# A hybrid decoder layer on eight cores: step streams merged by how late the engines are, the feed-forward shifted by half a stage, full contraction depth, and small vector work moved to GpSimd

## The chip, the cores and the metric

One Trainium2 chip, all 8 cores; each core computes two of the sixteen batch rows and none talks to another. The metric is the device time of the slowest core in microseconds (us). The program is one launch.

## The reference, cut to what matters

```python
def reference(x, ln1_w, w_in, ..., w_up, w_down):      # x: 16 x 2048 x 1024, float32
    xn = rms_norm(x, ln1_w)
    nq, nkc, nvc, nks, nvs, nkw, nvw, ngate, rq, rk, rv, rg = split(xn @ w_in)   # 1024 -> 2840
    o_nsa = nsa_mixer(...)     # 8 query heads, 2 key groups, head width 64; three branches, gated and summed:
                               #   c: compressed keys (127), s: 8 best blocks of 64 keys, w: window of 256 keys
    o_ret = retention_mixer(...)   # 4 heads, decaying state, chunks of 128, group norm, swish gate silu(rg)
    h = x + concat[o_nsa, o_ret] @ w_out
    return h + square(relu(rms_norm(h) @ w_up)) @ w_down       # 1024 -> 4096 -> 1024
```

Queries and keys of the attention are normalized, then rotated (`x * cos + rotated(x) * sin`); those of the retention are rotated only.

## The kernel before, in words

A core walks over 8 chunks of 512 tokens (4 per batch row). A chunk passes three stages: `dense_proj` (layer norm already done; eleven 128-row projections with their rotations, values, gates, key compression), attention with retention, and `dense_ffn` (output projection, second layer norm, up and down projections). In iteration `it` of `whole()` (L457 on) the attention of chunk `it`, the feed-forward of chunk `it-1` and the projections of chunk `it+1` run side by side, so there are ten iterations from -1 to 8; the first has projections alone, the last feed-forward alone.

All of it is a list of steps in one order, written by a planner. Each stage yields a stream of (cost, step) pairs, and `merged` (L439) always takes the next step of the stream of which the smallest share of its cost is done. The costs are PE microseconds alone: a step that is only DVE or ACT work costs 0. A `("gap", x)` holds a stream back by a share of its own cost. `after` names a few steps that must have been emitted first. The retention's 28 small steps per chunk are threaded into the attention stream, over its first 55%.

**Every engine executes its part of every step in that one order** (`order()`), so whatever an engine waits for holds all later steps of that engine. PE writes to three rings of PSUM banks: "S" (3 banks: scores, retention), "P" (2: accumulators of the attention), "F" (3: all dense work); a bank is free again when ACT or DVE has read it (`evac`). `relu_t` has two buffers: PE up projection, ACT relu into `relu_t`, POOL square into `actT`, PE down projection.

Places that the change and the prediction touch:
- **Rotation** (`rot`, DVE, L1086 to L1148): `ru = q*cos` (L1095), `rw = rotated*sin` out of PSUM (L1097), `rw = ru+rw` (L1105), then two 64-row multiplications by the norm (L1140) or by the decay (L1112). 11 per chunk, one buffer `rw`.
- **Branch** (`branch`, DVE, L1216 to L1258): reciprocal of the denominator, gate, scaled output out of PSUM (L1239, L1247), and for the branches w and s the sum with what is there (L1257 into `o_nsa`, L1253 into `mrow`). 24 per chunk.
- **Retention's last step** (`ret` 6, DVE): normalize (L1327), multiply by the gate into `mrow` (L1334).
- **Swish gate** (`rg`, `rgx`, `rg2`, `rg3`): ACT exp and copy (L957, L961), DVE `xw*retw` (L1157), POOL `ge+1` (L1440), ACT ln and exp (L966, L968), POOL product (L1448).
- **Scores** (L659 to L695): a c or w score multiplies with 96 or 64 rows of the 128 (`depth`), an s score with all 128, since rows 96 to 127 of `QT` hold the block mask that `maskT` writes (ACT, L994). Small matmuls with `tri` (L685, L689) add the causal masks.
- **Probability-value products** (`pv`, L717) follow their score two pieces later (`LAG`).
- The layer norms: ACT square sum and `rstd` (L860 to L866), DVE `rows` (L1072), PE transposes (L534), DVE `T8x`/`T8h` (L1083).
- Weights come through five buffers `WS`: for the first use of a kind POOL loads and casts them (L1376 on) and SP writes them back as bf16 to `wcache`; from then on SP loads them from there (L1481). A load is issued at the step `wfree` of the buffer's former weights, and waits for their last matmul.

## Time and profile before

| | us |
|---|---|
| median of 3 runs (lowest, highest) | 2244.38 (2239.96, 2251.67) |
| the profiled execution | 2245.07 |
| its span, slowest core (other cores) | 2244.0 (2224.0 to 2240.8) |
| PE busy | 1900.7 (85%) |
| DVE / ACT / POOL busy | 1129.1 / 1055.6 / 439.5 (50 / 47 / 20%) |
| share of the last-ending chain: PE / DVE / issue / DMA / ACT | 65 / 13 / 10 / 4 / 4% |

The profile takes one execution on the slowest core. A row of the groups of instructions gives line, engine, operation, what is written and read, its shape and count, then busy time in all and mean duration in ns, then the idle time of that engine just before and what ended it. PE's busy time is of overlapping matmuls, so the time that one takes from the stream is read from the distance of starts, not from its duration. In the tables of stretches PEclk is TensorE's granted clock as a share of 2.4 GHz; there are two levels, 2.4 and 1.2 GHz.

### The profile page before, as it was taken

The page shows a single profiled execution, that of the slowest core. Times are in us where ns is not written, and L with a number is a line of the kernel's source. Part 1 is how long each engine was busy: PE and PEld are TensorE (multiplying, and loading weights), DVE is VectorE, ACT ScalarE, POOL GpSimd, SP SyncE. Part 2 cuts the span into 40 slices and gives each one's busy share as a digit, 9 for nine tenths or more (in the row PEclk, how much of TensorE's full clock was granted, in tenths as well). Part 3 has the DMA queues.
Part 4 walks back from the last instruction along what each step waited for, and adds up shares of the span by engine and source line. Part 5 has one row for each costly group of instructions (what it writes and reads, how often), then busy time and mean ns, then how long its engine had stood idle before and what let it go on. Part 6 is the DMA issues. An engine that isn't in the chain of part 4 may idle for free.

```text
span 2244.0 us, 44732 instructions; the slowest of 8 cores (2224.0 to 2244.0 us)
## 1 busy us (share of the span) xinstructions
PE 1900.7 (85%) x13527; PEld 987.1 (44%) x13776; DVE 1129.1 (50%) x2647; ACT 1055.6 (47%) x2113; POOL 439.5 (20%) x421
## 2 busy tenths in 40 slices
PE   3656678789898987979869898988889898899799
PEld 2223344334453544535435344544445454455444
DVE  4557654464646346463365736655464735342311
ACT  3344554345553555535644355444555355546311
POOL 2210202123020220202202130122302021122022
PEclk9878889899998998989989999999999899899999
DMA  9967459778442252423425236322524224222442
GB/s 154 132 153 161 88 150 175 170 182 205 154 170 85 105 181 82 157 74 113 165 83 189 95 124 198 144 102 76 197 94 178 86 108 157 89 95 96 149 149 95
DMA packets 91042, 300.67 MB, mean 134 GB/s; under 512 B 10528, under 2 KB 50496, under 8 KB 66112
## 3 DMA queue, kind: packets, MB, share of 16 engines
q1 hardware_dynamic: 46224, 261.87, 33.1%
q0 software_dynamic: 44592, 35.93, 12.2%
q8 instruction: 125, 2.05, 0.4%
q14 instruction: 101, 0.83, 0.1%
HBM read 290.13 MB, written 43.57 MB: 149 GB/s over the span
## 4 chain that ended last, share of the span: by engine, by line
PE 65%; DVE 13%; issue 10%; DMA 4%; ACT 4%; POOL 2%; DVEq 1%; another core or an unknown queue 0%; ACTq 0%; POOLq 0%; SPq 0%
PE pb L813 17%; PE pb L829 17%; PE pb L677 6%; PE pb L796 5%; PE pb L552 5%; PE pb L606 4%; PE pb L717 4%; DMA sb_WS<-w_down 2%; PE pb L534 2%; DVE sb_rw L1097 1%; DVE sb_rw L1105 1%; DVE sb_rows L1072 1%; PE pb L685 1%; ACT sb_PT L986 1%; DMA sb_WS<-w_in 1%
## 5 line engine op out<-in xcount | busy, mean ns | idle before, releaser
L986 ACT ACTIVATE sb_PT<-pb 128x512 bf16<-128x512 f32 (+2 forms) x832 | 453.7, 575 | 374.9 <-PE pb L717 155.5
L813 PE MATMUL pb<-sb_T8h,sb_WS 128*128 128x512 bf16 x1983 | 484.7, 387 | 37.5 <-DVE sb_T8h L1083 23.0
L829 PE MATMUL pb<-sb_WS,sb_actT 128*128 128x512 bf16 x1989 | 482.3, 385 | 17.7 <-DMA sb_WS<-w_down 10.6
L1463 POOL TENSOR_TENSOR sb_actT<-sb_relu_t 128x512 bf16<-128x512 f32 x256 | 270.7, 1058 | 1008.2 <-ACT sb_relu_t L1019 1008.0
L1360 DVE TENSOR_TENSOR sb_xh<-sb_xh,pb 128x512 f32<-128x512 f32 x256 | 175.9, 687 | 448.2 <-PE pb L829 436.7
L1019 ACT ACTIVATE sb_relu_t<-pb 128x512 f32<-128x512 f32 x256 | 152.8, 597 | 336.7 <-PE pb L813 327.0
L813 PEld LDWEIGHTS pb<-sb_T8h,sb_WS 128*128 128x128 bf16 x2048 | 194.6, 99 | 243.9 <-issue 52.8
L829 PEld LDWEIGHTS pb<-sb_WS,sb_actT 128*128 128x128 bf16 x2048 | 194.7, 99 | 223.7 <-issue 33.8
L552 PE MATMUL pb<-sb_T8x,sb_WS 128*128 128x512 bf16 x677 | 186.9, 422 | 50.4 <-DVE sb_vcmpT L1199 11.2
L677 PE MATMUL pb<-sb_QT,sb_ksT 128*128 128x512 bf16 (+3 forms) x594 | 192.6, 350 | 4.0 <-ACT sb_QT L994 1.4
L717 PEld LDWEIGHTS pb<-sb_vs_aug,sb_PT 128*128 128x128 bf16 x2176 | 132.8, 99 | 119.6 <-issue 38.1
L717 PE MATMUL pb<-sb_vs_aug,sb_PT 128*128 128x65 bf16 x2176 | 161.4, 195 | 26.5 <-ACT sb_PT L986 22.3
L534 PE MATMUL pb<-sb_ident,sb_rows 128*128 128x128 bf16 x512 | 48.1, 250 | 117.9 <-DVE sb_rows L1072 107.3
L552 PEld LDWEIGHTS pb<-sb_T8x,sb_WS 128*128 128x128 bf16 x704 | 69.2, 104 | 145.7 <-issue 91.5
L606 PE MATMUL pb<-sb_WS,sb_T8x 128*128 128x512 bf16 x499 | 117.6, 379 | 10.4 <-DVE sb_rw L1097 9.8
L796 PE MATMUL pb<-sb_WS,sb_mT 128*128 128x512 bf16 x496 | 117.0, 389 | 2.9 <-ACT sb_mT L875 2.0
L685 PE MATMUL pb<-sb_tri,sb_ident 128*128 128x128 bf16 x512 | 98.6, 226 | 2.7 <-ACT sb_PT L986 2.3
L1232 DVE RECIPROCAL sb_rdi<-pb 128x4 f32<-128x4 f32 x128 | 22.7, 177 | 155.0 <-PE pb L717 154.5
L1455 POOL CAST sb_state_bf<-sb_state 128x256 bf16<-128x256 f32 x32 | 14.0, 438 | 410.8 <-DVE sb_state L1309 406.1
L534 PEld LDWEIGHTS pb<-sb_ident,sb_rows 128*128 128x128 bf16 x512 | 37.3, 112 | 127.3 <-issue 126.8
L1348 DVE TENSOR_TENSOR sb_xh<-sb_xr,pb 128x512 f32<-128x512 f32 x64 | 43.9, 688 | 85.9 <-PE pb L796 85.7
L886 ACT ACTIVATE sb_sqb<-pb 128x512 bf16<-128x512 f32 x56 | 33.4, 596 | 96.3 <-PE pb L552 96.1
(178 smaller groups left out, 2578.8 us busy)
## 6 DMA issues: line engine op xcount, KB each, us to landing
sb_WS<-wcache SPq DMA_DIRECT2D x168, 1024.0 KB, 5.4
sb_xr<-x SPq DMA_DIRECT2D x64, 512.0 KB, 4.7
wcache<-sb_WS SPq DMA_DIRECT2D x25, 1024.0 KB, 10.3
out<-sb_xh SPq DMA_DIRECT2D x32, 512.0 KB, 7.3
sb_WS<-w_in POOLq DMA_DIRECT2D x10, 1024.0 KB, 19.0
sb_WS<-w_up POOLq DMA_DIRECT2D x8, 1024.0 KB, 15.5
sb_WS<-w_down POOLq DMA_DIRECT2D x8, 1024.0 KB, 14.8
sb_WS<-wcache SPq DMA_DIRECT2D x6, 560.0 KB, 5.0
```

The costliest lines, as they stand in the source:

```text
L534: mm = pe.transpose(bankh[b][:, kc * 128:(kc + 1) * 128], src[:, kc * 128:(kc + 1) * 128], ident)
L552: mm = pe.matmul(bank[b], w[:, kc, TCOL[name]:TCOL[name] + 128], T8["x"][:, kc, :], start=kc == 0, stop=kc == 7, skip_group_check=True)
L606: mm = pe.matmul(bank[b], T8["x"][:, kc, t * 128:(t + 1) * 128], w[:, kc, :], start=kc == 0, stop=kc == 7, skip_group_check=True)
L677: mm = pe.matmul(bank[b][:, col:col + hi - lo], kmat[0:depth, g, at_ * 128:(at_ + 1) * 128], q[0:depth, lo:hi], start=i == 0, stop=stage = ...
L717: mm = pe.matmul(o3[:, qs, :], pt[:, c0:c0 + 128], v, start=opening, stop=last, skip_group_check=True)
L796: mm = pe.matmul(bank[b], mT[t % 2][:, kc, :], w[:, kc, :], start=kc == 0, stop=kc == 7, skip_group_check=True)
L813: mm = pe.matmul(bank[b], w[:, kc, fs * 128:(fs + 1) * 128], T8["h"][:, kc, :], start=kc == 0, stop=kc == 7, skip_group_check=True)
L829: mm = pe.matmul(bank[b], actT[:, i, t * 128:(t + 1) * 128], w[:, i, :], start=i == 0, stop=i == 7, skip_group_check=True)
L986: act.activation(PT[slot][:, lo:hi], bank[b][:, lo:hi], AF.Exp, scale=0.125).then_inc(*up("act_exp"))
L1019: act.activation(relu_t[fs % 2], bank[b], AF.Relu).then_inc(*up("act_up"))
L1360: dve.tensor_tensor(dst, dst, bank[b], ALU.add).then_inc(*up("dve_res"))
L1463: pool.tensor_tensor(actT[:, i, :], relu_t[fs % 2], relu_t[fs % 2], ALU.mult).then_inc(*up("pool_up"))
```

## The change

- **Merging.** Every step has three costs (PE, DVE, ACT). A stream advances by PE + 0.4 DVE + 0.2 ACT. `merged` keeps a planned PE clock and, for DVE and ACT, how late each is against it; a step which would take one of them beyond 3 us is moved back by four times the excess. A gap now is absolute: the stream's next step waits until the planned clock has moved by the gap and by the larger lateness. The retention is a stream of its own.
- **Feed-forward shifted.** The last half of the down projections (`D30`, `D31`: 8 of 32 `down` steps and the stores) goes to the head of the next iteration's feed-forward stream, ahead of the transposes of the new chunk.
- **Full contraction.** c and w scores multiply all 128 rows; the unused rows of `kwT`, `kcmpT` and `QT` are zeroed at the start. Since w scores now read the mask rows of `QT`, `maskT` comes after all w scores of the group, behind a `flush(0)` and ahead of a gap of 2 us.
- **To POOL:** the sums of the branches w and s (with two buffers `otmp`); the last multiplication of eight of the eleven rotations for rows 0 to 63 (two buffers `rw`), DVE keeps rows 64 to 127; the retention's gate multiplication; `xw*retw`. `ge` has one buffer in place of two.

```diff
@@ attention(n)
                     if a[-1]:
-                        out.append((0.0, ("branch",) + a[:4]))
+                        out.append(("branch",) + a[:4])
...
-                        if a[3] == "w" and a[2] == 2:
-                            out.append((0.25, ("maskT", n, a[1])))
...
                             flush(LAG)
+                    if stage == "w":
+                        flush(0)
+                        out.append(("maskT", n, g))
+                        out.append(("gap", 2.0))
             flush(0)
-            todo = [(0.3 if p < 4 else 0.0, ("ret", n, s, p)) for s in range(4) for p in range(7)]
-            every = max(1, int(len(out) * 0.55) // len(todo))
...
+            return out
+
+        def retention(n):
+            return [("ret", n, s, p) for s in range(4) for p in range(7)]
@@ new costs (PE, DVE, ACT)
+        COST = {
+            "T": (0.43, 1.22, 0.0), "ln": (0.0, 0.0, 1.75), "lnr": (0.0, 0.75, 0.0), "wout": (3.42, 1.4, 0.0),
+            "up": (1.71, 0.0, 0.6), "down": (1.71, 0.7, 0.0), "vc": (1.71, 0.0, 1.6), "kvg": (1.2, 0.0, 0.8),
...
+            if kind == "rot":
+                return 0.22, {"kc": 4.5, "rk0": 2.1, "rk1": 2.1}.get(TASKS[st[2]], 2.75), 0.0
@@ merged(streams, past)
+                    while place[i] < len(s) and s[place[i]][0] == "gap":
+                        held[i] = clock + s[place[i]][1] + max(late)
+                        place[i] += 1
...
+                    pe_, *rest = cost_of(st)
+                    rank = done[i] / full[i] * span + (1e3 if held[i] > clock else 0.0)
+                    for q in range(2):
+                        rank += 4.0 * max(0.0, late[q] + rest[q] - pe_ - 3.0)
...
+                clock += pe_
+                late = [max(0.0, late[q] + rest[q] - pe_) for q in range(2)]
@@ whole()
                     streams.append(attention(it))
+                    streams.append(retention(it))
+                ffn = []
+                if it >= 2:
+                    ffn += dense_ffn(it - 2)[1]
                 if it >= 1:
-                    streams.append(dense_ffn(it - 1))
+                    ffn += dense_ffn(it - 1)[0]
+                if it == NT:
+                    ffn += dense_ffn(it - 1)[1]
+                streams.append(ffn)
@@ pe: score
-                    depth = {"c": 96, "w": 64, "s": 128}[stage]
...
-                        mm = pe.matmul(bank[b][:, col:col + hi - lo], kmat[0:depth, g, at_ * 128:(at_ + 1) * 128],
-                                       q[0:depth, lo:hi],
+                        mm = pe.matmul(bank[b][:, col:col + hi - lo], kmat[:, g, at_ * 128:(at_ + 1) * 128],
+                                       q[:, lo:hi],
@@ act: maskT
                     act.wait_ge(*ready)
+                    act.wait_ge(*tok["scored", "w", n, g])
@@ pool: new parts of steps
+                elif kind == "branch" and st[4] != "c":
...
+                    pool.wait_ge(*tok["o_c", r])
+                    pool.wait_ge(*tok["otmp", r % 2])
...
+                        pool.tensor_tensor(mrow[:, :, hq * 64:(hq + 1) * 64], dst, otmp[r % 2],
+                                           ALU.add).then_inc(*up("pool_mix"))
...
+                        pool.tensor_tensor(dst, dst, otmp[r % 2], ALU.add).then_inc(*up("pool_mix"))
...
+                elif kind == "rot" and TASKS[st[2]] not in ("kc", "rk0", "rk1"):
...
+                    low = rw[j % 2][0:64, :]
+                    pool.wait_ge(*tok["rsum", n, j])
...
+                        pool.tensor_tensor(dst, low, rs[j % 2][0:64, :], ALU.mult).then_inc(*up("pool_rope"))
...
                 elif kind == "rgx":
                     _, n, t = st
-                    pool.wait_ge(*tok["ge", n, t])
-                    pool.tensor_scalar(ge[t % 2], ge[t % 2], 1.0, 1e18, ALU.add, ALU.min).then_inc(*up("pool_proj"))
+                    pool.wait_ge(*tok["xr_g", n, t])
+                    pool.tensor_tensor(xw, xw, retw, ALU.mult).then_inc(*up("pool_proj"))
+                    tok["xw", n, t] = at("pool_proj")
+                    pool.tensor_scalar(ge, ge, 1.0, 1e18, ALU.add, ALU.min).then_inc(*up("pool_proj"))
...
+                elif kind == "ret" and st[3] == 6:
...
+                    pool.wait_ge(*tok["yn", n, s])
+                    pool.wait_ge(*tok["rgw", n, s])
...
+                    pool.tensor_tensor(mrow[:, s, 512:1024].rearrange("p (h v) -> p h v", h=4), ysb,
+                                       rgw[:, s, :].rearrange("p (h v) -> p h v", h=4),
+                                       ALU.mult).then_inc(*up("pool_ret"))
```

DVE waits in turn for `otmp_read` and `rw_low` before it writes those buffers again, PE for `roped_low` beside `roped`. Three memsets of DVE at the start are added or widened (`kwT`, `QT`, `kcmpT`).

## Rows read from the trace of the kernel before

**Rows 1.** The page, part 1 (span and busy time of the engines).
```profile
span 2244.0 us, 44732 instructions; the slowest of 8 cores (2224.0 to 2244.0 us)
PE 1900.7 (85%) x13527; PEld 987.1 (44%) x13776; DVE 1129.1 (50%) x2647; ACT 1055.6 (47%) x2113; POOL 439.5 (20%) x421
```
**Rows 2.** The list of cores: the slowest core's span and mean granted clock.
```profile
core 0: 2244.0 us, clock 0.935
```
**Rows 3.** Stretches by iteration: length, PE, PEld, DVE, ACT, POOL busy, PEclk, DMA, GB/s.
```profile
0.00:135.40 135.40, 62.39 (x436) 33.15 (x441) 63.76 (x105) 49.43 (x105) 38.56 (x44) 0.85 0.96 146
135.40:280.20 144.80, 97.98 (x784) 55.95 (x793) 101.39 (x281) 75.04 (x164) 21.45 (x20) 0.82 0.55 129
...
825.80:1113.20 287.40, 252.56 (x1934) 133.56 (x1968) 140.14 (x330) 156.87 (x312) 48.74 (x46) 0.95 0.33 118
...
1358.80:1616.90 258.10, 228.09 (x1619) 117.48 (x1648) 142.64 (x330) 124.22 (x248) 49.98 (x46) 0.95 0.38 135
...
2095.30:2244.00 148.70, 131.09 (x628) 60.85 (x639) 35.77 (x49) 29.46 (x52) 33.31 (x32) 0.97 0.35 128
```
**Rows 4.** Waits of PE, longest first: us in total, times, longest.
```profile
PE pb L534 <- DVE sb_rows L1072: 107.3, 42, 12.1
PE pb L717 <- ACT sb_PT L986: 25.1, 25, 2.9
PE pb L813 <- DVE sb_T8h L1083: 23.0, 8, 6.7
...
PE pb L606 <- DVE sb_rw L1097: 9.8, 6, 1.7
```
**Rows 5.** Waits of PE in the last stretch alone, 2095.3 to 2244 us.
```profile
PE pb L534 <- DVE sb_rows L1072: 8.0, 4, 2.2
```
**Rows 6.** Timeline of PE around a score of the w branch: start, duration, line.
```profile
1000.82 0.28 PE L717 MATMUL pb<-sb_vw_aug,sb_PT 128*128 128x65 bf16 x4
1001.04 0.39 PE L677 MATMUL pb<-sb_QT,sb_kwT 64*128 64x256 bf16 x2
1001.36 0.23 PE L689 MATMUL pb<-sb_tri,sb_ident 128*128 128x128 bf16 x1
```
**Rows 7.** The same around a score of the s branch.
```profile
1608.31 0.28 PE L717 MATMUL pb<-sb_vs_aug,sb_PT 128*128 128x65 bf16 x4
1608.43 0.38 PE L677 MATMUL pb<-sb_QT,sb_ksT 128*128 128x384 bf16 x2
1608.65 0.28 PE L685 MATMUL pb<-sb_tri,sb_ident 128*128 128x128 bf16 x2
```
**Rows 8.** Groups of instructions that the change touches.
```profile
L1463 POOL TENSOR_TENSOR sb_actT<-sb_relu_t 128x512 bf16<-128x512 f32 x256 | 270.7, 1058 | 1008.2 <-ACT sb_relu_t L1019 1008.0
...
L677 PE MATMUL pb<-sb_QT,sb_kwT 64*128 64x384 bf16 (+1 forms) x352 | 74.8, 287 | 0.9 <-DVE sb_T8h L1083 0.4 <-issue 0.4
...
L1105 DVE TENSOR_TENSOR sb_rw<-sb_ru,sb_rw 128x512 f32<-128x512 f32 x72 | 55.2, 766 | 7.9 <-DVE sb_rw L1097 0.5
...
L1140 DVE TENSOR_TENSOR sb_QT<-sb_rw,sb_rs 64x512 bf16<-64x512 f32 x64 | 43.8, 685 | 8.1 <-DVE sb_rw L1105 7.7
L1448 POOL TENSOR_TENSOR sb_rgw<-sb_xw,sb_ge 128x512 bf16<-128x512 f32 x32 | 40.7, 1271 | 79.4 <-ACT sb_ge L968 69.7 <-ACT sb_rv L949 9.6
...
L1253 DVE TENSOR_TENSOR sb_mrow<-sb_o_nsa,sb_otmp 128x256 bf16<-128x256 f32 x64 | 32.6, 510 | 7.1 <-DVE sb_otmp L1247 1.2
L1257 DVE TENSOR_TENSOR sb_o_nsa<-sb_o_nsa,sb_otmp 128x256 f32<-128x256 f32 x64 | 31.8, 497 | 6.7
...
L1334 DVE TENSOR_TENSOR sb_mrow<-sb_ysb,sb_rgw 128x512 bf16<-128x512 f32 x32 | 22.9, 716 | 7.4 <-DVE sb_ysb L1327 7.0 <-PE pb L534 0.5
```
**Rows 9.** Durations of one line: ns min/median/max (out of SBUF; out of PSUM; POOL).
```profile
L1105 DVE TENSOR_TENSOR sb_rw<-sb_ru,sb_rw x72: 692/693/1524, 39.9 to 1792.0; 128x512 f32<-128x512 f32 x72
...
L1097 DVE TENSOR_TENSOR sb_rw<-pb,sb_sin x88: 676/684/692, 39.1 to 1810.8; 128x512 f32<-128x512 f32 x88
...
L1440 POOL TENSOR_SCALAR sb_ge<-sb_ge x32: 1911/1920/2751, 103.4 to 1865.0; 128x512 f32<-128x512 f32 x32
```

More of the change, by code:

```diff
@@ L439, in merged @@
         def merged(streams, past):
-            paid = [sum(c for c, _ in s if c != "gap") for s in streams]
-            total = sum(paid)
-            streams = [[(st * p / total, None) if c == "gap" else (c, st) for c, st in s] for s, p in zip(streams, paid)]
-            full = [sum(c for c, _ in s) for s in streams]
+            weight = [[0.0 if st[0] == "gap" else sum(f * c for f, c in zip((1.0, 0.4, 0.2), cost_of(st))) for st in s]
+                      for s in streams]
+            full = [max(sum(w), 1e-9) for w in weight]
+            span = sum(full)
             done = [0.0] * len(streams)
             place = [0] * len(streams)
+            held = [0.0] * len(streams)
+            clock = 0.0
+            late = [0.0, 0.0]
             while any(place[i] < len(s) for i, s in enumerate(streams)):
```

246 lines of the change are left out of this document (146 added, 100 removed), and 3 rows, old and new, of the table COST.

## The prediction

> **What bounds the kernel now.** I read the page's first part, then the stretches by iteration, then PE's waits, then the timeline where PE waits. PE is busy 1900.7 of 2244.0 us, the next engine 50% [rows 1]: PE is the bound, and two things lengthen its part. It stands idle for 343 us, and it runs at the lower of its two clock levels for a share of the time: the mean clock of 0.935 [rows 2] means 2 x 0.065 = 13%, 292 us at 1.2 GHz. The stretches [rows 3] place both. The first iteration is idle for 73 us at clock 0.85 with the DMA 96% busy: weights set its pace, and the change moves no weight there. The last, feed-forward alone, is idle for 18 us. So 252 us of idleness lie in the eight iterations between, some 20 to 47 us in each; from iteration 1 on PE is 84 to 92% busy and DVE about half (in iteration 0, without feed-forward, DVE is busy for 101 of 145 us and PE for 98). What ends the idleness is mostly DVE [rows 4]: 107 us in 42 waits for `sb_rows`, 23 for `sb_T8h`, then small ones for banks and tiles behind rotations. The 25 lines of that view which name DVE add up to 235 us in 127 waits; the same view cut to the first stretch gives 43 of them, and to the last one 11 (8 of these for `sb_rows` [rows 5]), so 181 us lie between. DVE isn't short of time there; it is late, because the planner costed its work at zero and put rotations (four or five operations of 0.7 us) and branches next to each other.
>
> **Full contraction.** Four products of 65 columns ahead of a w score take 1001.04 - 1000.82 = 0.22 us, ahead of an s score 0.12; the 512 columns of the w score take 0.32 us until the next line starts, those of the s score 0.22 [rows 6, 7]. So a change of depth costs PE 0.1 us on the way in and 0.1 on the way out. The 352 narrow matmuls [rows 8] stand in 8 x 8 x 3 = 192 pieces: 192 x 0.2 = 38 us of PE's own time. The c scores (96 rows) show no such step in the timeline and I give them nothing. PE is the bound most of the time, so I take four fifths: **-30** (0 to -38). The Trainium skill says otherwise ("TensorE: Matmul & The Clock Gate", Why this matters for your kernels): a matmul of 32 rows takes as long as one of 128, so depth is free. By that rule the term would be 0. The rows differ, and I follow them. The added memsets cost nothing: they run at the very start, in a stretch in which DVE is busy for 64 of 135 us [rows 3] and x and the weights are still on their way.
>
> **Work taken from DVE.** Branch sums 32.6 + 31.8, gate multiplication 22.9, the product for `xw` the same once more (same shape) [rows 8]; of the rotations one half each of 64 at the 0.69 us of the `QT` row, 44. Sum 154 us, so DVE falls from 1129 to about 975. A rotation is 0.7 us shorter of about 3 on DVE. None of this lies on the path by its busy time; it counts through lateness.
>
> **Work given to POOL.** A two-input operation on 512 elements takes 1271 ns there against 716 on DVE [rows 8]; its half for 256 elements I estimate at 0.7 us. 64 half rotations x 1.27 (time goes by columns, not rows, as on DVE: L1140 on 64 rows takes 685 ns, L1105 on 128 rows 693 [rows 8, 9]) = 81, 128 sums x 0.7 = 90, 32 x 1.27 twice = 81: +252 us, POOL at 692 us or 31%. What hides it is POOL's idleness (1008 us ahead of the squares alone [rows 8]); the price if that cover fails is the third rival's.
>
> **Order.** The wait for `sb_rows` exists because `ln`, `lnr` and the transposes follow one another in the stream with costs near zero. Now each advances its stream, gaps are true microseconds, and a rotation isn't put where DVE is 3 us late. It will not take everything: the first transpose of the second norm has still no gap behind its `lnr`, and in the last iteration nothing can be put between: its four waits stay [rows 5]. I take half of the 181 us: **-90** (0, if the order only shifts the waits, to -150). With the idleness part of the low clock goes: outside the first stretch (clock 0.85: 41 of its 135 us) 251 us run at 1.2 GHz; if a third of that goes, and PE works in 0.6 of it at half speed, 84 x 0.6 x 0.5 = **-25** (0 to -60).
>
> **Feed-forward shifted.** The 8 `down` steps are the same work elsewhere: 14 us less in iteration 1, 14 more in iteration 8. They cover the wait for the last branch at each start; that wait is small today. **0** (+5 to -10).
>
> **What the change adds.** (a) `flush(0)` before `maskT`, 16 times: PE waits for the exponentials just issued, 1.0 us each by 25.1/25 [rows 4], unless other streams stand between: **+8** (0 to 16). ACT's new wait is none, since PE has passed these scores. (b) The swish chain: POOL now waits for the copy and multiplies first, so `ge` comes 0.6 (ACT's copy, estimated as long as one of its passes over 512 columns) + 1.3 = 1.9 us later, 32 times. ACT waits for it at L966, and the exponentials of the scores, which fill PV and ring "S", are queued behind. The next step of that stream is a 1.7 us matmul group away and two other streams share PE, so I take **+10** (0 to 60). (c) POOL's queue: weight loads by POOL in iterations -1 to 1 now stand behind rotations and sums that wait for DVE, a few us each: **+5** (0 to 20). (d) `rot` from 7 on and `rv` of the next chunk must follow the last state update of this one. That update used to come at 55% of the attention, now at 25/28 of an evenly spread stream; the projections stall in the plan and then come in a lump with their gaps: **+10** (0 to 40). (e) The port that DVE and POOL share: `L1105`, with both inputs in SBUF, has a median of 693 ns and a maximum of 1524; `L1097`, with one input in PSUM, never exceeds 692 [rows 9]. Operations of the first kind wait for POOL. L1105 averages 766 ns [rows 8], so 0.073 x 72 = 5 us are lost there, and some 350 such operations lose about 25; with POOL half as busy again on fewer such operations, about +10 on DVE, **+5** on the path (0 to 15). The Trainium skill has this as a rule ("SBUF — State Buffer", on the shared port pair): a lock held for a whole instruction, the loser fully blocked. The trace agrees, and the rule speaks against moving work to POOL.
>
> **Sum.** -30 - 90 - 25 + 8 + 10 + 5 + 10 + 5 = -107. From the profiled execution of 2245.1 us: 2138; it stands 0.7 us above the median of the runs. Forecast **2138 us** (-4.7%), own range 2090 to 2195.
>
> **Rivals.**
> *The order shifts the waits* (chance 0.17). For it: in the last stretch, with DVE and ACT nearly free, PE still waits 2 us for each `sb_rows` [rows 5]; part of what it waits for is the norm's own latency, which no order of steps shortens. Only the contraction and some DVE relief count: -30 - 15 + 33 = -12, that is 2195 to 2240, centre 2230.
> *The planner does better* (0.13). Against it: the costs are fixed numbers while the clock varies. The waits fall by four fifths, low clock with them: -38 - 145 - 45 + 15 = -213, 2030 to 2090.
> *POOL becomes the link* (0.12), the slower side. POOL executes in order. A sum or a half rotation whose DVE part is late holds the square behind it; `relu_t` has two buffers, so ACT stops at L1019 one or two squares later, and with it all exponentials, and then PE. Price: 192 such operations (128 sums, 64 halves) x 1 us, three quarters of them beside a feed-forward, = +144, against which only -30 and half of -115 stand: +57, about 2300. It decides when ACT's wait for POOL at L1019, now 5 us in all, passes 100. Against it: a rotation's excess over 3 us is penalized, and two up groups give 3.4 us of slack.
> *Depth is free* (0.05, within the forecast's share): the two steps of 0.1 us in [rows 6] have another cause, such as the new weights' first use, and stay; then the sum is 2245 - 77 = 2168, inside the forecast's range. It is the case of the skill's rule above.
> *The change doesn't do what it says* (below 0.02): depth is a plain slice and the steps are emitted as listed, so no.
>
> **How the numbers follow.** Forecast 0.58, the others 0.17, 0.13, 0.12. For 8 in 10 the range keeps the forecast's whole, most of the weak case and a good part of the strong one, also the ends of (b) and (d): 2065 to 2235. About 0.5% (11 us) is what a measurement of this kernel can tell from no change. Faster by more than that (under 2233): 0.58 + 0.13 + two thirds of 0.17 = 0.82; within: 0.07; slower: 0.11.
>
> **What would show it.** Contraction: L677 with `kwT` reads 128 rows, and the next line starts 0.22 us after it. Order: waits for `sb_rows` under 75 us (40 of today's stand in the first and last stretch), PE's idleness near 250, clock about 0.95. DVE near 980 us, POOL near 690, no new line above 10 us among PE's waits that names POOL or ACT `sb_QT`. ACT's wait at L966 up to 40 us. The forecast is wrong if PE's busy time does not fall, if ACT waits for POOL over 100 us, or if waits only change their names.

## The result: 7.5% slower, and the profile after

The changed kernel takes **2416.13 us** (median of 4 runs), against 2247.17 us for the kernel before in the same comparison: a ratio of 1.0747 [1.0703, 1.0790], +169 us. I had forecast 2138 us, in a range from 2065 to 2235. Some executions of these kernels are slower, at a lower clock on one die; the ratios leave them out and the medians do not, so a median can stand above its ratio (most of all in e16, whose undisturbed runs average 2197.5). The profiled execution of the changed kernel has a span of 2409.3 us on its slowest core.

The page of the changed kernel, part 1 (span and busy time of the engines; [rows 1] before):

```profile
span 2409.3 us, 45491 instructions; the slowest of 8 cores (2390.1 to 2409.3 us)
PE 1921.5 (80%) x13539; PEld 1020.3 (42%) x13776; DVE 1012.1 (42%) x2393; ACT 1041.5 (43%) x2113; POOL 723.1 (30%) x677
```

The work has moved as it was meant to: DVE is 117 us down, POOL 284 us up. But PE's idle time has grown from 343 to 488 us, and its busy time from 1901 to 1922 although it has less to do. The list of cores says why the second:

```profile
core 6: 2409.3 us, clock 0.920
```

0.920 means 2 x 0.080 x 2409 = 385 us at 1.2 GHz, where before it was 292 [rows 2]. So the span grew by 145 us of idleness and by 21 us of PE's own work, which the lower clock stretches by more than the contraction shortens it.

Both counts need care: on two of the eight cores of each profile, these two among them, some 240 of the 13776 matmul records are missing (the count behind `x` is 13527 and 13539), and with them about 20 us of PE's busy time. The six cores with all records give, on average, 1919 us busy and 313 idle before, 1945 busy and 452 idle now. The growth is nearly the same, but some 20 of the 343 us of idleness that the prediction starts from were missing records.

The waits tell where PE stands idle. Waits of PE in the changed kernel (us in all, times, longest; [rows 4] before):

```profile
PE pb L582 <- DVE sb_rows L1127: 154.2, 42, 15.9
PE pb L765 <- ACT sb_PT L1038: 91.5, 98, 4.9
PE pb L818 <- POOL sb_mrow L1543: 36.9, 7, 6.5
PE pb L863 <- DVE sb_T8h L1138: 23.0, 8, 4.6
PE pb L654 <- DVE sb_rw L1154: 17.5, 10, 1.9
PE pb L725 <- ACT sb_PT L1038: 17.5, 19, 4.9
PE pb L818 <- POOL sb_state_bf L1552: 13.1, 1, 13.1
```

The wait for the normalized rows, which the new order was to halve, is 47 us longer, in 42 waits as before. The wait of the probability-value products for ACT's exponentials has gone from 25 us in 25 places to 91.5 in 98, with 17.5 more on the scores. Two waits that name POOL are new, 37 and 13 us. None of these engines is short of time: DVE is at 42%, ACT at 43%, POOL at 30%.

The timeline of PE shows its form. PE in the changed kernel from 1262 us on (start, duration, line; in brackets the idle time before it and what ended it):

```profile
1262.27 0.27 PE L818 MATMUL pb<-sb_rv,sb_innb 128*128 128x128 bf16 x1 [6.25 <-POOL sb_mrow L1543]
...
1264.17 0.59 PE L806 MATMUL pb<-sb_rqx,sb_rkT 128*128 128x128 bf16 x4 [0.25 <-ACT sb_ysb L1058]
1269.12 0.27 PE L818 MATMUL pb<-sb_rv,sb_innb 128*128 128x128 bf16 x1 [4.37 <-POOL sb_mrow L1543]
...
1270.35 1.06 PE L582 MATMUL pb<-sb_ident,sb_rows 128*128 128x128 bf16 x8
...
1274.19 0.38 PE L765 MATMUL pb<-sb_vs_aug,sb_PT 128*128 128x65 bf16 x4 [1.28 <-ACT sb_PT L1038]
...
1281.43 0.28 PE L765 MATMUL pb<-sb_vs_aug,sb_PT 128*128 128x65 bf16 x4 [1.08 <-ACT sb_PT L1038]
```

From one L818 to the next are 6.85 us, and PE is idle for 4.6 of them. The timeline of DVE over the same stretch shows what it waits for:

```profile
1263.88 0.61 DVE L1356 SCALAR_TENSOR_TENSOR sb_state<-sb_state,sb_gam,pb 128x128 f32<-128x128 f32 x2 [2.08 <-PE pb L829]
1264.40 0.86 DVE L1364 BATCH_NORM_STATS2 sb_bst<-sb_ysb 128x6 f32<-128x128 f32 x4
1265.37 0.38 DVE L1368 BATCH_NORM_AGGREGATE sb_mv<-sb_bst 128x2 f32<-128x6 f32 x4
1266.54 1.12 DVE L1374 TENSOR_SCALAR sb_ysb<-sb_ysb,sb_mv,sb_rsd 128x128 f32<-128x128 f32 x4 [0.80 <-ACT sb_rsd L1064]
1267.57 0.48 DVE L1334 TENSOR_TENSOR sb_kz<-pb,sb_zeta 128x128 bf16<-128x128 bf16 x2
1267.97 0.69 DVE L1343 TENSOR_TENSOR sb_innb<-pb,sb_dmatp 128x512 bf16<-128x512 f32 x1
```

The retention's sub-chunks follow one another with nothing between. DVE takes its steps in the one order, so it normalizes the last sub-chunk (with a turn through ACT in the middle) before it writes `kz` and `innb` of the next, and PE waits for `innb`. (Before, PE's waits for `innb` came to 9.4 us in all, in 5.) POOL's gate product for the last one runs beside `innb` and ends 0.4 us behind it, so the row names POOL; the profile puts a wait down to the last to end. Behind these lines comes a run of attention steps alone, which goes at the pace of ACT. In the table of stretches (columns as [rows 3]), the 40 us that hold all this have a clock of 0.72, the 60 us ahead of them 0.94:

```profile
1190.00:1250.00 60.00, 47.31 (x423) 29.21 (x427) 37.94 (x94) 24.99 (x60) 7.07 (x6) 0.94 0.48 158
1250.00:1290.00 40.00, 21.80 (x175) 13.95 (x177) 26.43 (x87) 21.14 (x45) 10.55 (x13) 0.72 0.20 81
```

From the step lists of the two kernels, without a run, I counted the longest unbroken run of steps of one stream in iterations 2 to 7 (numbered as in `whole()`, without the weight steps `wuse` and `wfree` and the stores; the expectations below call these iterations 2 to 6): before 10 of the attention, 1 of the retention, 4 of the feed-forward; changed 73, 13 and 16. The 73 stand in iteration 7; up to iteration 6 the longest run of the attention is 34, against 8 before.

Theory L (**lumps**): a gap sets `held = clock + gap + max(late)`, which keeps a stream back by far more than its 2 us when DVE or ACT is late. While it is held, whatever stream is free runs alone, however far ahead it is; once let go, the held stream is behind all others and is taken again and again until it has caught up. The planner's own state in iteration 4, which the timeline above shows, has both. The 13 retention steps come while the attention is held (4.2 us to go), the feed-forward too (1.6 us), and the projections wait by `after` for a step of the attention. Soon after, 34 attention steps come while the feed-forward is held (19.2 us to go). Then the feed-forward, at 27% of its steps' cost where the attention is at 63%, catches up in runs.

Rival P (**POOL**): the moved work makes results late, through a third engine. Rival M (**mask**): the new place of `maskT` and its `flush(0)` break the attention's pipeline. Rival S: the shifted feed-forward.

### The profile page after: what moved, and what is told of

The parts are those of the page before. It is cut to its first block, busy times and chain, and to the rows that moved or that the text cites. A ratio compares the mean times of both kernels' runs of the same rounds, so it can differ in the third digit from the quotient of the medians.

```text
span 2409.3 us, 45491 instructions; the slowest of 8 cores (2390.1 to 2409.3 us)
## 1 busy us (share of the span) xinstructions
PE 1921.5 (80%) x13539; PEld 1020.3 (42%) x13776; DVE 1012.1 (42%) x2393; ACT 1041.5 (43%) x2113; POOL 723.1 (30%) x677
## 4 chain that ended last, share of the span: by engine, by line
PE 61%; DVE 12%; issue 12%; ACT 8%; POOL 3%; DMA 3%; DVEq 1%; ACTq 0%; another core or an unknown queue 0%; POOLq 0%; SPq 0%
PE pb L879 18%; PE pb L863 18%; PE pb L725 5%; PE pb L600 4%; PE pb L846 4%; PE pb L765 4%; ACT sb_PT L1038 3%; PE pb L654 3%; DMA sb_xr<-x 2%; PE pb L582 2%; DVE sb_rows L1127 2%; ACT sb_rows L910 1%; DVE sb_rw L1154 1%; DVE sb_rw L1162 1%; DMA sb_WS<-wcache 1%
## 5 line engine op out<-in xcount | busy, mean ns | idle before, releaser
L1038 ACT ACTIVATE sb_PT<-pb 128x512 bf16<-128x512 f32 (+2 forms) x832 | 432.8, 578 | 218.5 <-PE pb L765 127.0
L863 PE MATMUL pb<-sb_T8h,sb_WS 128*128 128x512 bf16 x1999 | 473.4, 390 | 26.7 <-DVE sb_T8h L1138 23.0
L879 PE MATMUL pb<-sb_WS,sb_actT 128*128 128x512 bf16 x2000 | 467.4, 387 | 6.0 <-POOL sb_actT L1560 2.3
L863 PEld LDWEIGHTS pb<-sb_T8h,sb_WS 128*128 128x128 bf16 x2048 | 200.6, 100 | 262.9 <-issue 49.7
L879 PEld LDWEIGHTS pb<-sb_WS,sb_actT 128*128 128x128 bf16 x2048 | 200.6, 99 | 238.8 <-issue 22.3
L725 PE MATMUL pb<-sb_QT,sb_ksT 128*128 128x512 bf16 (+3 forms) x587 | 187.3, 351 | 9.9 <-ACT sb_PT L1038 6.4
L765 PEld LDWEIGHTS pb<-sb_vs_aug,sb_PT 128*128 128x128 bf16 x2176 | 121.2, 98 | 169.1 <-issue 129.6
L582 PE MATMUL pb<-sb_ident,sb_rows 128*128 128x128 bf16 x512 | 54.2, 271 | 155.5 <-DVE sb_rows L1127 154.2
L654 PE MATMUL pb<-sb_WS,sb_T8x 128*128 128x512 bf16 x503 | 121.3, 388 | 18.6 <-DVE sb_rw L1154 17.5
L1491 POOL TENSOR_TENSOR sb_o_nsa<-sb_o_nsa,sb_otmp 128x256 f32<-128x256 f32 x64 | 52.6, 822 | 232.2 <-DVE sb_otmp L1303 229.5
L1487 POOL TENSOR_TENSOR sb_mrow<-sb_o_nsa,sb_otmp 128x256 bf16<-128x256 f32 x64 | 46.4, 726 | 249.9 <-DVE sb_otmp L1303 249.4
```

The costliest lines, as they stand in the source:

```text
L582: mm = pe.transpose(bankh[b][:, kc * 128:(kc + 1) * 128], src[:, kc * 128:(kc + 1) * 128], ident)
L654: mm = pe.matmul(bank[b], T8["x"][:, kc, t * 128:(t + 1) * 128], w[:, kc, :], start=kc == 0, stop=kc == 7, skip_group_check=True)
L725: mm = pe.matmul(bank[b][:, col:col + hi - lo], kmat[:, g, at_ * 128:(at_ + 1) * 128], q[:, lo:hi], start=i == 0, stop=stage == "c", skip_ ...
L765: mm = pe.matmul(o3[:, qs, :], pt[:, c0:c0 + 128], v, start=opening, stop=last, skip_group_check=True)
L863: mm = pe.matmul(bank[b], w[:, kc, fs * 128:(fs + 1) * 128], T8["h"][:, kc, :], start=kc == 0, stop=kc == 7, skip_group_check=True)
L879: mm = pe.matmul(bank[b], actT[:, i, t * 128:(t + 1) * 128], w[:, i, :], start=i == 0, stop=i == 7, skip_group_check=True)
```

## Experiments

Every kernel here computes the full result. Medians are in us and ratios are to the kernel before on the same chip, with 95% intervals.

### One part at a time

**e1_contraction**: before, with full contraction and the new place of `maskT`, and the old planner.

```diff
-                        if a[3] == "w" and a[2] == 2:
-                            out.append((0.25, ("maskT", n, a[1])))
...
+                    if stage == "w":
+                        flush(0)
+                        out.append((0.25, ("maskT", n, g)))
...
-                        mm = pe.matmul(bank[b][:, col:col + hi - lo], kmat[0:depth, g, at_ * 128:(at_ + 1) * 128],
-                                       q[0:depth, lo:hi],
+                        mm = pe.matmul(bank[b][:, col:col + hi - lo], kmat[:, g, at_ * 128:(at_ + 1) * 128],
+                                       q[:, lo:hi],
```

> The kernel before, with full contraction alone: w and c scores multiply all 128 rows, the unused rows are zeroed, and maskT is emitted after all w scores of a group, behind a flush of the pending products (its place in the old planner's order moves by that and by nothing else). Theory A (a change of contraction depth costs PE 0.2 us per piece, 192 pieces, 38 us): 2205 to 2225. The rival by which depth is free: 2240 to 2255. In the trace of A the line after a w score of 512 columns starts 0.22 us after it.

**e2_oldplan**: all of the change but the planner and the shift (e1 with the work moved to POOL).

> The changed kernel body (full contraction, all of the work on POOL, two buffers otmp and rw, one ge) in the order of the old planner (old merged, no shift of the feed-forward, retention threaded in as before, maskT after the w scores). Theory 1 (the new order is what costs: streams that were blocked or held run in lumps when they are let go): 2195 to 2235, near the run with contraction alone. Theory 2 (POOL is the link: its queue holds ACT and PE): 2350 to 2410, near the changed kernel. A half-and-half result near 2300 would mean both.

**e3_planner**: the change without the work moved to POOL.

> The kernel body of before with full contraction, in the new planner's order with the shifted feed-forward, and no work moved to POOL. Theory 1 (order): 2370 to 2430, waits for sb_rows near 150 us and for sb_PT near 90 us as in the changed kernel. Theory 2 (POOL): 2180 to 2230. If both need each other (lumps hurt only since POOL stands in the chain), 2280 to 2340.

**e4_noshift**: the change without the shift.

```diff
-                    ffn += dense_ffn(it - 1)[0]
...
+                    streams.append(dense_ffn(it - 1)[0] + dense_ffn(it - 1)[1])
```

> The changed kernel without the shift of the feed-forward: all of chunk it-1's feed-forward in one stream of iteration it, everything else as changed. The shift puts 8 down steps ahead of the transposes of the mixed rows, for which the last retention steps and the s branches of the running chunk have to wait in the plan. If the shift makes the lumps: 2280 to 2340. If it is harmless or useful and gaps and the separate retention make them: 2400 to 2440 (the plan without it has the longer runs of attention steps, 101 in a row in place of 73).

| | median | ratio | PE / DVE / POOL busy |
|---|---|---|---|
| e1_contraction | 2241.01 | 0.9954 [0.9935, 0.9972] | 1887.5 / 1136.1 / 438.2 |
| e2_oldplan | 2256.44 | 1.0029 [1.0012, 1.0046] | 1894.6 / 1032.3 / 720.3 |
| e3_planner | 2395.07 | 1.0651 [1.0617, 1.0685] | 1939.9 / 1112.6 / 437.3 |
| e4_noshift | 2477.18 | 1.1014 [1.0982, 1.1045] | 1971.7 / 1019.5 / 722.5 |

All four of these profiles have all matmul records. For later comparisons, PE's busy and idle time and mean granted clock of more runs, each the average of the six cores whose profile has all 13776 (us):

| | PE busy | PE idle | clock |
|---|---|---|---|
| before | 1919 | 313 | 0.937 |
| e7_maskpos | 1924 | 325 | 0.936 |
| e1_contraction | 1884 | 348 | 0.939 |
| e8_shift | 1879 | 329 | 0.940 |
| e10_weights | 1866 | 301 | 0.952 |
| e3_planner | 1934 | 451 | 0.926 |
| e5_nolate | 1914 | 356 | 0.938 |
| changed | 1945 | 452 | 0.921 |

Planner and shift alone carry +6.5% (e3). Against e1 that is 154 us: in the table 103 us of idleness, and 50 us of PE's own work at a lower clock. The waits of PE in e3_planner show the retention's wait under its own name, no shorter than the row that names POOL's `sb_mrow` in the changed kernel (36.9 us):

```profile
PE pb L815 <- DVE sb_innb L1346: 54.3, 10, 7.8
```

POOL's work adds 15 us under the old planner (2256.4 - 2241.0) and 21 under the new (2416.1 - 2395.1), with more than 100 us of DVE's work gone each time: in these two orders rival P has about a tenth of the loss. Rival S falls: without the shift it is 61 us worse. Waits of PE in e4_noshift; the retention's wait has nearly doubled, from 36.9 us, with the lumps (the longest run of attention steps is 101 there, of the retention 23):

```profile
PE pb L576 <- DVE sb_rows L1121: 172.4, 49, 15.9
PE pb L812 <- POOL sb_mrow L1537: 65.5, 13, 6.5
```

### Inside the planner

**e5_nolate**: the change, with lateness taken out of the gaps.

```diff
-                        held[i] = clock + s[place[i]][1] + max(late)
+                        held[i] = clock + s[place[i]][1]
```

> The changed kernel with one term of the planner taken out: a gap holds a stream until the planned clock has moved by the gap, and no longer by the larger lateness of DVE and ACT besides. In the plan the longest run of attention steps in iterations 2 to 6 falls from 73 to 17, that of retention steps from 13 to 2. Theory G (the lateness inside the gaps holds streams for 5 to 30 us, and they then run in lumps): 2230 to 2300. Theory R (the separate retention stream and what must wait for it cost, with gaps or without): 2360 to 2420.

**e6_nogap**: the change, with the same line as `held[i] = clock`.

> The changed kernel with gaps of length zero (a gap ends at once; costs, weights, the penalty for lateness, the retention's stream and the shift stay). Theory G: near the run without lateness in its gaps, 2220 to 2300; by how much it is above it is what the true gaps are worth (transposes right behind their layer norm: up to 8 waits of 2 us in each of 8 iterations, so up to +60). Theory R: 2360 to 2420.

e5: 2277.17, 1.0138 [1.0104, 1.0172]; e6: 2265.59, 1.0087 [1.0063, 1.0110]. One term of one line is worth 2416.1 - 2277.2 = **139 us** of the 169; the gaps themselves about 12 more, with intervals that touch. The longest runs fall with it, from 73, 13 and 16 to 17, 2 and 10 (e5) and 14, 2 and 8 (e6). Waits of PE in e5_nolate:

```profile
PE pb L582 <- DVE sb_rows L1127: 118.8, 33, 15.9
PE pb L765 <- ACT sb_PT L1038: 86.1, 82, 4.0
```

PE's idleness is down by 96 us (452 to 356 in the table), and its busy time by 31, with the clock back at 0.938. The first line has lost 35 us. Both waits of the retention that named POOL are gone (36.9 and 13.1 us), and the one for `innb` is 2.1 us. The wait for `PT` hardly moved, so that one isn't of the long runs' making. Theory L holds for most of the loss, but not for that line.

### The mask's place, and the contraction's price

**e7_maskpos**: before, with `maskT` behind `flush(0)` at the end of the w scores, and nothing else (the first five changed lines of e1's diff).

> The kernel before with maskT emitted after all w scores behind a flush, as in the run with contraction alone, but scores as deep as before (96, 64 and 128 rows). It prices the move of maskT by itself. Theory A (contraction is worth 25 to 38 us and the move of maskT costs 15 to 28 of them): 2262 to 2278. Rival (contraction is worth the 10 us that the other run showed, and the move is free): 2245 to 2255.

2261.73, 1.0070 [1.0048, 1.0092]: moving `maskT` costs 16 us by itself (2261.7 against 2246, which is 2261.73/1.0070). Then full depth, with the memsets and ACT's wait that it needs, takes the kernel from 1.0070 to 0.9954, **26 us**. PE's busy time falls by more, from 1924 to 1884 us in the table at nearly the same clock, and 23 us of idleness come back. (The profiled cores alone would give 1913.1 and 1887.5; e7's lacks 248 matmul records.) The timeline of PE in e1_contraction around a w score, to be read against [rows 6]:

```profile
1000.96 0.28 PE L717 MATMUL pb<-sb_vw_aug,sb_PT 128*128 128x65 bf16 x4
1001.08 0.38 PE L677 MATMUL pb<-sb_QT,sb_kwT 128*128 128x256 bf16 x2
1001.30 0.22 PE L689 MATMUL pb<-sb_tri,sb_ident 128*128 128x128 bf16 x1
```

Four products of 65 columns now take 0.12 us ahead of the score, not 0.22, and its 512 columns 0.22, not 0.32. All pieces say so: on core 4 the median distance of starts from the last such product to the score is 125 ns in e7 and 29 in e1, from the score to its mask matmul 202 and 109. What moving the mask costs is a wait that wasn't there. Waits of PE in e1_contraction:

```profile
PE pb L535 <- DVE sb_rows L1075: 122.8, 43, 12.9
PE pb L717 <- ACT sb_PT L986: 31.4, 30, 3.4
...
PE pb L677 <- ACT sb_QT L995: 18.1, 15, 2.8
```

The s scores, next in the stream, now stand right behind the mask, and wait for ACT to write it (in e7 13.9 us in 12 waits; before 1.4). In the changed kernel, where a gap of 2 us follows the mask, the three waits of PE for `sb_QT` are 3.3 us in all: there this price is not paid in this form.

**e8_shift**: e1 with `maskT` ahead of the flush in place of behind it, and the shift, still in the old planner.

```diff
                     if stage == "w":
-                        flush(0)
                         out.append((0.25, ("maskT", n, g)))
+                        flush(0)
...
-                    streams.append(dense_ffn(it - 1))
+                    ffn += dense_ffn(it - 1)[0]
```

> The kernel before, old planner, with two parts of the change: full contraction, and the shift of the feed-forward by its last 8 down steps. maskT comes right after the last w score and ahead of the flush, so that four or five small products and a branch lie between it and the first s score. If the shift is worth something by itself (it was worth 61 us under the new planner): 2180 to 2215. If it only repaired the new planner's lumps: 2225 to 2240, the gain of contraction alone with up to 15 us more for the place of maskT.

**e13_place**: e8 without the shift.

> The run with the shift, without the shift: old planner, full contraction, maskT right after the last w score and ahead of the flush. Against the run with contraction alone (2241 us, maskT behind the flush) it prices the place of maskT, against the run with the shift (2219 us) the shift. If the shift is what helped: 2230 to 2242. If the place of maskT did: 2218 to 2225.

e8: 2219.4, 0.9873 [0.9850, 0.9897]; e13: 2225.4, 0.9899 [0.9877, 0.9921]. Against e1 at 0.9954, one line moved over another gives 0.55%, 12 us: the flushed products now stand between the mask and its readers, and the wait of the scores for `sb_QT` falls from 18.1 to 7.9 us. The shift's own 0.26% can't be told from nothing here.

### Does a planner that knows three engines help?

**e9_cleanplan**: e8's kernel body (nothing moved to POOL) and streams under the new planner with `held[i] = clock`, so with three costs, the penalty and the separate retention, without gaps.

> The kernel body of before with full contraction, in the new planner's order with gaps of length zero, maskT ahead of the flush, the shift, the penalty and the separate retention; nothing moved to POOL. Against the run with the shift (2219 us: old planner, same body) it shows what the rest of the new planner (weights of three engines, penalty beyond 3 us, retention as a stream) is worth. If ordering by lateness is useful once the gaps are gone: 2180 to 2210. If it is worth nothing: 2215 to 2230. If the late retention still costs: 2235 to 2260.

**e14_retin**: e9 with the retention threaded into the attention as before.

```diff
-                    streams.append(retention(it))
```

> The planner without gaps (2208 us), with the retention's steps threaded into the first 55% of the attention as before, no stream of their own. If the late retention holds the next chunk's rotations and makes lumps: 2175 to 2195. If it is harmless: 2203 to 2213.

**e15_nopenalty**: e14 without the penalty of lateness.

```diff
-                    for q in range(2):
-                        rank += 4.0 * max(0.0, late[q] + rest[q] - pe_ - 3.0)
```

> The same with the penalty for lateness taken out as well, so that only weights, gaps of length zero and the planned clock's bookkeeping are left. What stays between it and the old planner with three-engine weights (2179 us) is only the gaps. If the penalty helps: slower than the run before it by 10 us or more. If it hurts: faster by as much. If gaps matter little: within 10 us of 2179.

**e10_weights**: e8 with one line more in the old `merged`. A step counts PE + 0.4 DVE + 0.2 ACT by the change's `cost_of`; gaps stay shares of their stream, and there is no lateness at all.

```diff
+            streams = [[x if x[0] == "gap" else (sum(f * c for f, c in zip((1.0, 0.4, 0.2), cost_of(x[1]))), x[1])
+                        for x in s] for s in streams]
```

> The run with the shift (old planner, full contraction, shift), with one thing of the new planner in it: a stream advances by PE + 0.4 DVE + 0.2 ACT instead of PE alone; gaps stay shares of a stream, there is no penalty, the retention stays threaded in. If the costs of DVE and ACT space out the steps that make PE wait: 2185 to 2210, waits for sb_rows under 90 us. If they do nothing: 2215 to 2225.

**e16_weights2**: e10 with 0.8 and 0.4 in place of 0.4 and 0.2.

> The old planner with the shift, full contraction and the three-engine weights, with DVE's and ACT's weights doubled to 0.8 and 0.4. If the weights are the lever and 0.4/0.2 is too little: 2155 to 2175. If they are past their best: 2180 to 2200.

**e18_weights_noshift**: e10 without the shift.

> The fastest version so far without the shift of the feed-forward. If the shift is worth something with a good order too: ratio 0.973 to 0.985. If it only repaired the new planner's holds: 0.966 to 0.971.

| | median | ratio |
|---|---|---|
| e9_cleanplan | 2208.27 | 0.9794 [0.9759, 0.9829] |
| e14_retin | 2194.71 | 0.9762 [0.9736, 0.9789] |
| e15_nopenalty | 2190.61 | 0.9744 [0.9716, 0.9771] |
| e10_weights | 2178.92 | **0.9680** [0.9655, 0.9706] |
| e16_weights2 | 2211.22 | 0.9784 [0.9753, 0.9814] |
| e18_weights_noshift | 2202.30 | 0.9792 [0.9771, 0.9813] |

e10 is the fastest of all, 3.2% under the kernel before and 1.9% under e8, which differs from it in the step costs alone. So costing DVE and ACT is right, and it is the simple part of the new planner that carries it: the penalty is worth nothing (e15 to e14), the separate retention nothing that the intervals tell (e14 to e9). What is left between e15 and e10 is how gaps count, as nothing or as shares of their stream: the shares are worth 0.64%, 14 us, with intervals just apart. Doubled weights lose half of what the weights gained over e8 (e16). The shift, lost in the noise under the old costs, is worth 1.1% under the new (e18: 0.9792 against 0.9680). The page and PE's waits of e10_weights:

```profile
span 2176.7 us, 44999 instructions; the slowest of 8 cores (2157.6 to 2176.7 us)
PE 1870.6 (86%) x13776; PEld 992.0 (46%) x13776; DVE 1114.9 (51%) x2649; ACT 1044.6 (48%) x2113; POOL 437.7 (20%) x421
...
PE pb L579 <- DVE sb_rows L1119: 100.6, 35, 12.9
PE pb L761 <- ACT sb_PT L1030: 24.1, 25, 4.1
```

The list of cores shows a clock of 0.951 for this one, 213 us at 1.2 GHz where before there were 292. In the table PE's idleness is 28 us less than in e8, and 12 less than before; its busy time is 14 less than in e8, at the higher clock, and 53 less than before, of which 35 came with the contraction (e1). The wait for `sb_rows` has hardly changed from [rows 4]: no order tried here removed it.

### POOL's work, under orders that are sound

**e11_poolall**: e8 and all of the work moved to POOL. **e12_poolnorot**: e11 with the rotations back on DVE. **e17_weights_pool**: e10 and all of POOL's work.

```diff
+                        pool.tensor_tensor(dst, dst, otmp[r % 2], ALU.add).then_inc(*up("pool_mix"))
...
+                        pool.tensor_tensor(dst, low, rs[j % 2][0:64, :], ALU.mult).then_inc(*up("pool_rope"))
```

> The run with the shift, with all of the change's work on POOL (branch sums, half rotations, retention's gate, xw). If POOL's work costs by its queue and its slow half rotations as it did under the old planner without the shift (15 us more than contraction alone): 2230 to 2240. If it is free: 2212 to 2225.

> The same as the run with all of the work on POOL, but the rotations stay wholly on DVE (64 half rotations that take POOL 1.78 us each, against the 1.27 us of a product on all 128 partitions). If these are the dear part, since a query's last rows then come 1.1 us later than from DVE and hold squares and state copies behind them: within 5 us of the run with the shift. If the sums and the gate cost: near the run with all.

> The fastest version so far (old planner, three-engine weights, shift, full contraction; 2179 us, ratio 0.968) with all of the change's work on POOL. If DVE's relief helps once the order is right: ratio 0.955 to 0.963. If POOL's work is bought with later results whatever the order: 0.970 to 0.978.

e11: 2228.0, 0.9893 [0.9844, 0.9942], beside 0.9873 for e8. e12: 2224.68, 0.9878 [0.9851, 0.9905]. e17: 2187.64, 0.9722 [0.9690, 0.9753], beside 0.9680 for e10. Some 100 us less work on DVE (1114.9 us in e10, 1018.0 in e17) buys nothing in either order, nor in that of e2, where it cost 15 us. By the ratios each of these three is on the slower side, by 1 to 9 us, with intervals that overlap.

## Why the prediction was wrong, point by point

**Order (-90) with its clock (-25): the step that failed.** I read the waits as lateness of engines that the planner didn't know, and took it that a planner which knows them removes half. The premise was right in kind: e10 adds nothing but those costs to e8, and they are worth 1.9%, some 41 us. But I read `merged` as what it was to do and not as what it does when a stream is let go. Two lines of the diff were enough to see it: the gap adds `max(late)`, and the stream taken is the one furthest behind. What is held comes in a lump, and meanwhile what is not held runs alone. The count of unbroken runs, which needs no chip, gives 73 steps in place of 10. Undoing the one term gave back 139 us (e5). In place of -115, planner and shift cost +154 (e3 against e1: 2395.1 - 2241.0): about 103 us of idleness where I had -90, and about 50 us of clock where I had -25.

**(d), the late retention, +10 (0 to 40).** I named the lump there, but only for the projections behind the retention, and at a fourteenth of what one term of the planner turned out to cost. That the retention itself turns serial, at 6.85 us a sub-chunk, I didn't see: 37 us of waits in the changed kernel, 54 in e3, where the kernel before had 9.4. Its lumps were a part of the planner's, not a term beside it.

**Rivals.** "The order shifts the waits" had the right sign of doubt with the wrong end: I let an order be worth 0 at worst. None of my cases gave an order a cost, and the slower side was left to POOL alone. "POOL becomes the link" decides at 100 us of ACT's wait at the relu. The waits of ACT in the changed kernel show it refuted, with 13.4 us there and 86 for all that names POOL:

```profile
ACT sb_ge L1009 <- POOL sb_rgw L1535: 35.0, 17, 4.0
ACT sb_ge L1018 <- POOL sb_ge L1527: 33.6, 15, 3.5
ACT sb_relu_t L1072 <- POOL sb_actT L1560: 13.4, 11, 3.2
```

**Contraction (-30).** Measured -26 (e7 to e1), by the steps of [rows 6, 7]. "Depth is free" is refuted with it. The Trainium skill ("TensorE: Matmul & The Clock Gate", Why this matters for your kernels) says that a single matmul of 32 rows takes as long as one of 128. The rows agree, with 0.39 us for two of 64 rows [rows 6] and 0.38 for two of 128 in e1. That depth is then free in a mixed stream was my inference, and the price is at the change between neighbours. Inside the term only the four fifths came about otherwise than I judged: PE's own time fell by all of the 38 us, and some 23 us of idleness came in.

**(a), the flush, +8.** Moving `maskT` cost 16 us (e7), the end of my range, in the old planner. I had looked at the flushed products and put ACT's side at none; the wait that counts there is the one for the mask, by the scores behind it (`L677 <- ACT sb_QT`, 18.1 us in e1). The changed kernel has a gap behind the mask, and my sign "no new line above 10 us that names ACT `sb_QT`" held there (3.3 us). What the flush costs in that kernel no run shows. The same sign failed for POOL, with 36.9 and 13.1 us.

**(b), the swish chain, +10.** The wait at L1018 is 33.6 us, inside the 40 that I named; it was 10.4 before. With the single `ge` buffer ACT waits 35.0 us for POOL's product at L1009, which I left out; before, it waited 16.0 us for the same product one operation later, at L961. Both are ACT's time, and what they cost the whole no run separated from the rest of POOL's work.

**(c), POOL's queue, +5.** PE has one such wait, of 13 us. POOL in the changed kernel, a weight load and what waited behind it, with PE's first matmul after:

```profile
374.58 0.88 POOL L1439 DMA_DIRECT2D sb_WS<-w_down  x1 [12.79 <-issue]
375.45 0.42 POOL L1552 CAST sb_state_bf<-sb_state 128x256 bf16<-128x256 f32 x1
...
376.23 0.26 PE L818 MATMUL pb<-sb_rv,sb_innb 128*128 128x128 bf16 x1 [13.05 <-POOL sb_state_bf L1552]
```

**(e), the port, +5.** The operations of DVE with both ends in SBUF are stretched, those out of PSUM never. A group of the kernel before, then the same one and the durations (min/median/max) of two lines in the changed kernel:

```profile
L1095 DVE TENSOR_TENSOR sb_ru<-sb_qnb,sb_cos 128x512 f32<-128x512 bf16 x88 | 62.1, 706 | 10.4 <-DMA sb_sin<-c_sin 6.9
```

```profile
L1150 DVE TENSOR_TENSOR sb_ru<-sb_qnb,sb_cos 128x512 f32<-128x512 bf16 x88 | 80.8, 918 | 8.6 <-DMA sb_sin<-c_sin 5.6
...
L1162 DVE TENSOR_TENSOR sb_rw<-sb_ru,sb_rw x72: 692/693/1812, 44.6 to 1950.7; 128x512 f32<-128x512 f32 x72
...
L1154 DVE TENSOR_TENSOR sb_rw<-pb,sb_sin x88: 677/684/692, 43.8 to 1956.1; 128x512 f32<-128x512 f32 x88
```

This group lost 18.7 us, and the two groups of 32 that write `sb_rows` (mean from 775 to 974 ns and from 746 to 920) another 12. So DVE lost about 30 us to POOL in three groups where I had 10 in all: the term was three times too small on DVE. The rule of the shared port in the Trainium skill ("SBUF — State Buffer") and the trace agree. The price on the path is inside e2's 15 us.

**Work taken from DVE and given to POOL.** DVE 1012 where I said 975, POOL 723 where I said 692. The port's 30 us and 7 us of memsets (DVE 1129.1 to 1136.1 in e1) are DVE's difference; POOL's is the same port, as the last section shows. That DVE's relief counts "through lateness" was the premise behind these terms, and no order here bears it out. That a rotation sent through POOL lengthens a chain that somebody waits for would explain it, but is only argued: e11 and e12, with and without the rotations there, can't be told apart.

**Shift (0).** Worth 1.1% in a good order (e18), 61 us under the lumpy one (e4). Where the shift comes in, PE's wait for `sb_rows` gets shorter: 126.9 to 107.6 us from e13 to e8, 128.2 to 100.6 from e18 to e10. I had looked for its worth at the wait for the last branch alone.

**What stays open.** The parts don't close. From e6 (1.0087) to e9 (0.9794) are 2.9%, 66 us, for POOL's work gone and the mask ahead of its flush. The two were worth 0.75% (e1 to e2) and 0.55% (e1 to e13) under the old planner, so more than half is unplaced. PE's waits for ACT's `sb_PT` and `sb_QT` are 93 us in e6 and 52 in e9, so most of the 66 us goes through ACT. If it is POOL's doing, POOL's work costs some 50 us in that order, and not the tenth that e2 and the changed kernel show; no run has the moved work alone under the planner of e9. Nor did I separate what makes up the 91.5 us for `PT` (66.8 in e3, 86.1 in e5, 36.8 in e9), and 12 us of e6's gain over e5 may be anything that gaps do.

## What to carry to other kernels

A planner change is an algorithm: run it on paper (the longest unbroken run of one stream, the time a stream is held) before pricing it by its intention, and give it a cost, not only a smaller gain, at the bad end. In an order shared by in-order engines, a serial chain must have other work between its links; here, giving steps honest costs for all engines kept it so and gained 1.9%, while holding streams by lateness undid it and cost 139 us. Moving work off an engine that was 50% busy bought nothing here in four orders. And before two PE busy times are compared, the counts of matmul records behind them must be the same.

## What the runs showed of the hardware that I had not expected

A multiplication that is split between DVE and POOL makes the two collide at the port that they share. Durations (min/median/max) of products of POOL in the changed kernel:

```profile
L1502 POOL TENSOR_TENSOR sb_rqx<-sb_rw,sb_xit x16: 1260/1778/1787, 94.4 to 1951.5; 64x512 bf16<-64x512 f32 x16
...
L1525 POOL TENSOR_TENSOR sb_xw<-sb_xw,sb_retw x32: 1257/1268/1603, 104.6 to 1999.6; 128x512 f32<-128x512 f32 x32
```

Half the partitions take 1.78 us, all of them 1.27. It looks as if POOL were slower on half; the timeline of DVE and POOL says otherwise:

```profile
88.50 1.28 POOL L1519 TENSOR_TENSOR sb_QT<-sb_rw,sb_rs 64x512 bf16<-64x512 f32 x1
88.52 1.81 DVE L1162 TENSOR_TENSOR sb_rw<-sb_ru,sb_rw 128x512 f32<-128x512 f32 x1
...
94.37 0.69 DVE L1168 TENSOR_TENSOR sb_rqx<-sb_rw,sb_xit 64x512 bf16<-64x512 f32 x1
94.41 1.77 POOL L1502 TENSOR_TENSOR sb_rqx<-sb_rw,sb_xit 64x512 bf16<-64x512 f32 x1 [2.09 <-DVE sb_rw L1162]
95.16 1.57 DVE L1150 TENSOR_TENSOR sb_ru<-sb_qnb,sb_cos 128x512 f32<-128x512 bf16 x1
```

At 94.4 DVE starts on its upper half 0.04 us before POOL starts on the lower one; POOL's takes 1.77 us, and DVE's next operation then 1.57 in place of 0.69. At 88.5 POOL is first: it takes 1.28, and DVE's sum 1.81 in place of 0.69. Over all eight cores L1502 has a median of 1.78 us in the 120 cases with DVE's half beside it, and 1.26 in the 8 without. So the 81 us that I gave the half rotations (64 x 1.27) were right for the operation alone; they became 55.7 + 14.3 + 14.3 + 27.9 = 112 by waiting for DVE's other half, and in return DVE lost the 18.7 us at L1150. Splitting one product by partitions between these two engines sets them against each other nearly each time.

Nor had I expected that a step of 0.1 us for a change of matmul depth, both ways, would come through so fully: PE's busy time fell by 40 us for the 38 that the starts promise, and 26 reached the whole.
